# GLU in two passes over z for its first eight banks, and the last output tile in three column pieces with two stores

## What was changed

The first two chunks of the gate matmul are taken together: eight banks each get the matmuls of z's quarters 0, 1 and 2, after a wait for these three alone; then comes the wait for quarter 3, and eight matmuls that finish the eight banks. The other three chunks are as before. The down projection's last tile is computed in column pieces of 512, 256 and 256. Each piece has its own add, its own square sum and its own multiplication by the norm's weights; the first two square sums are added up with epsilon ahead of the third, which enters the root by the activation's scale and bias. The last scaling is done in two halves, by VectorE and by ScalarE, each with a store of its own: one issued by SyncE, one by ScalarE.

```diff
 W_ORDER = [12, 13, 14, 15, 8, 4, 9, 5, 10, 6, 0, 11, 7, 1, 2, 3]
 NWI = 6
 SLOT = {m: n % NWI for n, m in enumerate(W_ORDER)}
+
+
+TAIL = ((0, 512), (512, 768), (768, 1024))
 
 
 class Sig:
...
         RS = [mt("RS%d" % i, [128, NTILE]) for i in range(3)]
         LPR = mt("LPR", [128, 16, NEX])
         LPI = mt("LPI", [128, 16, NEX])
+        PSS = mt("PSS", [128, 8])
         RR = mt("RR", [128, 16])
         F16 = mt("F16", [128, 16])
         NL8R = mt("NL8R", [128, 16])
...
         LDX1 = [sig("ldx1_%d" % i) for i in range(4)]
         STY = [sig("sty%d" % i) for i in range(3)]
         STO = sig("sto")
+        STY2, YOA = sig("stya"), sig("yoa")
         STU, LDU, STZ, LDZ = ([sig("%s%d" % (n, j)) for j in range(4)] for n in ("stu", "ldu", "stz", "ldz"))
         STK, LDT = sig("stk"), sig("ldt")
 
...
                                           tile_position=(64 * g, 0), skip_group_check=True)
                 mm.then_inc(YP.sem, YP.up((j, k)))
 
+            def glu_pair():
+                bb = []
+                for j in range(3):
+                    e.wait_ge(*LDZ[j](7))
+                for q, m in product(range(2), range(4)):
+                    lo, hi = CH5[q]
+                    b = next(eight)
+                    for w in BK.turn(b, ("gl", q, m), SGA, (q, m)):
+                        e.wait_ge(*w)
+                    for k in range(3):
+                        e.matmul(PSUM[:, b, 0:hi - lo], lhsT=WGLU[:, k, m * 128:(m + 1) * 128],
+                                 rhs=MIX[4 + k][:, lo:hi], start=(k == 0), stop=False)
+                    bb.append(b)
+                e.wait_ge(*LDZ[3](7))
+                for (q, m), b in zip(product(range(2), range(4)), bb):
+                    lo, hi = CH5[q]
+                    e.matmul(PSUM[:, b, 0:hi - lo], lhsT=WGLU[:, 3, m * 128:(m + 1) * 128],
+                             rhs=MIX[7][:, lo:hi], start=False, stop=True).then_inc(GL.sem, GL.up((q, m)))
+
             def glu(q):
                 lo, hi = CH5[q]
-                if q == 0:
-                    for j in range(4):
-                        e.wait_ge(*LDZ[j](7))
                 for m in range(4):
                     b = next(eight)
                     for w in BK.turn(b, ("gl", q, m), SGA, (q, m)):
...
             bm(3, 3)
             bm(3, 4)
             e.wait_ge(*LDGLU(3))
-            for q in range(5):
+            glu_pair()
+            for q in range(2, 5):
                 glu(q)
             e.wait_ge(*LDWO(6))
             for t in range(NTILE):
...
             for f in range(1, NF):
                 for q in range(5):
                     gate_up(f, q)
-            for t in range(NTILE):
+            for t in range(NTILE - 1):
                 down(t)
+            t = NTILE - 1
+            for i, (lo, hi) in enumerate(TAIL):
+                b = next(eight)
+                for w in BK.turn(b, ("dn", t, i), Y1V, (t, i)):
+                    e.wait_ge(*w)
+                for f in range(NF):
+                    mm = e.matmul(PSUM[:, b, 0:hi - lo], lhsT=ACT_[f][:, t * 128:(t + 1) * 128],
+                                  rhs=WD[f][:, lo:hi], start=(f == 0), stop=(f == NF - 1))
+                mm.then_inc(DN.sem, DN.up((t, i)))
 
         def scalar(e):
             def sq(ci, t, x, junk):
...
             for f in range(1, NF):
                 for q in range(5):
                     silu(f, q)
-            for t in range(NTILE):
+            for t in range(NTILE - 1):
                 e.wait_ge(*Y1V((t, 1)))
                 sq(2, t, X1R[t % 4][:, :], JNK[:, :])
                 rt(2, t, 1)
+            t = NTILE - 1
+            for i, (lo, hi) in enumerate(TAIL):
+                e.wait_ge(*Y1V((t, i)))
+                e.activation(out=JNK[:, lo:hi], in_=X1R[t % 4][:, lo:hi], func=AF.Square,
+                             accum_out=PSS[:, i:i + 1]).then_inc(SQ.sem, SQ.up((2, t, i)))
+            e.wait_ge(*SQ((2, t, 2)))
+            e.wait_ge(*Y1V("rest"))
+            e.activation(out=PSS[:, 4:5], in_=PSS[:, 2:3], func=AF.Sqrt, scale=1.0 / D, bias=PSS[:, 3:4]).then_inc(
+                RT.sem, RT.up((2, t)))
+            e.wait_ge(*RCP((2, t)))
+            e.wait_ge(*YOV(("g", t)))
+            e.activation(out=YO[t % 3][:, 512:], in_=YO[t % 3][:, 512:], func=AF.Copy, scale=PSS[:, 5:6]).then_inc(
+                YOA.sem, YOA.up(t))
+            e.wait_ge(*YOA(t))
+            e.dma_start(out=y_o[t * 128:(t + 1) * 128, 512:], in_=YO[t % 3][:, 512:]).then_inc(STY2.sem, STY2.up(t, 16))
+            e.wait_ge(*STY2(t))
 
         def vector(e):
             def tt(o, a, b, op, key, *after):
...
                 for q in range(5):
                     act(f, q)
             e.wait_ge(*LDG3(0))
-            for t in range(NTILE):
+            for t in range(NTILE - 1):
                 x = X1R[t % 4]
                 e.wait_ge(*LDX1[t % 4](t))
                 for half in range(2):
...
                     e.wait_ge(*STY[t % 3](t - 3))
                 e.scalar_tensor_tensor(out=YO[t % 3][:, :], in0=x[:, :], scalar=RS[2][:, t:t + 1], in1=G3B[:, :],
                                        op0=MUL, op1=MUL).then_inc(YOV.sem, YOV.up(t))
+            t = NTILE - 1
+            x, y = X1R[t % 4], YO[t % 3]
+            e.wait_ge(*LDX1[t % 4](t))
+            e.wait_ge(*STY[t % 3](t - 3))
+            for i, (lo, hi) in enumerate(TAIL):
+                b = BK.of["dn", t, i]
+                e.wait_ge(*DN((t, i)))
+                e.tensor_tensor(out=x[:, lo:hi], in0=PSUM[:, b, 0:hi - lo], in1=x[:, lo:hi], op=ADD).then_inc(
+                    Y1V.sem, Y1V.up((t, i)))
+                e.wait_ge(*Y1V((t, i)))
+                e.tensor_tensor(out=y[:, lo:hi], in0=x[:, lo:hi], in1=G3B[:, lo:hi], op=MUL).then_inc(
+                    YOV.sem, YOV.up(("g", t) if i == 2 else ("g", t, i)))
+                if i == 1:
+                    e.wait_ge(*SQ((2, t, 1)))
+                    e.tensor_tensor(out=PSS[:, 3:4], in0=PSS[:, 0:1], in1=PSS[:, 1:2], op=ADD).then_inc(
+                        Y1V.sem, Y1V.up("sum"))
+                    e.wait_ge(*Y1V("sum"))
+                    e.tensor_scalar(out=PSS[:, 3:4], in0=PSS[:, 3:4], scalar1=1.0 / D, scalar2=EPS, op0=MUL,
+                                    op1=ADD).then_inc(Y1V.sem, Y1V.up("rest"))
+            e.wait_ge(*RT((2, t)))
+            e.reciprocal(out=PSS[:, 5:6], in_=PSS[:, 4:5]).then_inc(RCP.sem, RCP.up((2, t)))
+            e.wait_ge(*RCP((2, t)))
+            e.wait_ge(*YOV(("g", t)))
+            e.tensor_scalar(out=y[:, 0:512], in0=y[:, 0:512], scalar1=PSS[:, 5:6], scalar2=None, op0=MUL).then_inc(
+                YOV.sem, YOV.up(t))
 
         def gpsimd(e):
             def load_win(n):
...
                         e.wait_ge(*YOV(t - 1))
                     load_x1(t + 3)
                 e.wait_ge(*YOV(t))
-                e.dma_start(out=y_o[t * 128:(t + 1) * 128, :], in_=YO[t % 3][:, :]).then_inc(
+                cs = slice(0, 512) if t == NTILE - 1 else slice(0, D)
+                e.dma_start(out=y_o[t * 128:(t + 1) * 128, cs], in_=YO[t % 3][:, cs]).then_inc(
                     STY[t % 3].sem, STY[t % 3].up(t, 16))
             for t in range(NTILE - 3, NTILE):
                 e.wait_ge(*STY[t % 3](t))
```

More of the change, by code:

```diff
@@ L2 @@
 from contextlib import ExitStack
-from itertools import cycle
+from itertools import cycle, product
 import numpy as np
```

## What the kernel has to compute

```python
z = jax.nn.gelu(y.reshape(bsz, L, W_SSM))                        # W_SSM = 512
gate = jax.nn.sigmoid(z @ w_glu.astype(f32) + b_glu.astype(f32)) # "GLU"
out = (z * gate).astype(u.dtype)
...
x = x + jnp.concatenate([conv_out, ssm_out], axis=-1) @ w_out
hn = rms_norm(x, norm_ffn)
x = x + (jax.nn.silu(hn @ w_gate) * (hn @ w_up)) @ w_down
...
y = rms_norm(x, norm_final)     # x * rsqrt(mean(x*x) + eps) * g
```

## The kernel as it stood

| what | us |
|---|---|
| median of 3 timed runs | 877.5 |
| lowest, highest | 806.17, 921.96 |
| the profiled execution, its own time | 801.08 |
| its span on the slowest core (3) | 799.3 |
| spans of the 8 cores | 795.6 to 799.3 |
| TensorE matmul busy in that span | 731.8 (92%) |
| VectorE, ScalarE, GpSimd busy | 357.4, 242.3, 125.2 |

### Profiler output for the unedited kernel

One profiled execution on the slowest core, in us unless ns is written; L12 is line 12 of the kernel. 1 busy time (PEld: TensorE's weight loads), 2 busy tenths in 40 slices (PEclk: granted clock), 3 DMA queues, 4 the chain that ended last, 5 costly groups with the idle time before them and its releaser, 6 DMA issues.

```text
span 799.3 us, 12410 instructions; the slowest of 8 cores (795.6 to 799.3 us)
## 1 busy us (share of the span) xinstructions
PE 731.8 (92%) x4412; PEld 381.2 (48%) x4412; DVE 357.4 (45%) x514; ACT 242.3 (30%) x488; POOL 125.2 (16%) x152
## 2 busy tenths in 40 slices
PE   0598798897689999999999999999999999999996
PEld 0354464454344555555555555555555444444442
DVE  3899969989427885221222212222122123233322
ACT  5776353444264544111111111111111021111111
POOL 0508598416000000100100001001000000000000
PEclk9999899899989999999999999999999999999999
DMA  8927366239784876332422422423320323333321
GB/s 261 233 80 154 85 118 101 35 104 156 144 259 160 285 214 147 61 59 40 71 48 41 79 41 43 77 40 52 67 41 0 107 105 106 106 106 105 110 100 54
DMA packets 39642, 83.80 MB, mean 105 GB/s; under 512 B 3744, under 2 KB 18080, under 8 KB 39584
## 3 DMA queue, kind: packets, MB, share of 16 engines
q1 hardware_dynamic: 28928, 58.75, 24.0%
q0 software_dynamic: 10368, 24.12, 18.8%
q10 hardware_dynamic: 288, 0.15, 0.1%
HBM read 84.10 MB, written 23.02 MB: 134 GB/s over the span
## 4 chain that ended last, share of the span: by engine, by line
PE 80%; DVE 10%; issue 4%; DMA 3%; POOL 1%; ACT 0%; SPq 0%; DVEq 0%; ACTq 0%; POOLq 0%
PE PSUM L445 40%; PE PSUM L459 20%; PE PSUM L430 7%; PE PSUM L303 7%; PE PSUM L419 2%; DVE S L1083 2%; DVE TB L1008 1%; PE PSUM L283 1%; DMA WIN<-win 1%; DVE CA L1055 1%; DMA PARA<-para 1%; DVE PB L932 1%; DMA MIX<-z_s 1%; PE PSUM L404 1%; PE PSUM L346 1%
## 5 line engine op out<-in xcount | busy, mean ns | idle before, releaser
L445 PE MATMUL PSUM<-XT,WGU 128*128 128x436 bf16 (+1 forms) x1760 | 324.0, 347 | 0.0
L445 PEld LDWEIGHTS PSUM<-XT,WGU 128*128 128x128 bf16 x1760 | 171.9, 98 | 151.0
L1110 DVE TENSOR_TENSOR ACT<-PSUM,SIL 128x436 bf16<-128x436 f32 (+1 forms) x110 | 67.2, 611 | 252.8 <-PE PSUM L445 252.3
L459 PE MATMUL PSUM<-WD,ACT 128*128 128x512 bf16 x748 | 161.6, 379 | 1.0 <-DVE ACT L1110 1.0
L303 PE MATMUL PSUM<-XT,WIN 128*128 128x436 bf16 (+1 forms) x640 | 127.8, 357 | 16.7 <-DVE VX L1033 12.9
L913 ACT ACTIVATE SIL<-PSUM 128x436 f32<-128x436 f32 (+1 forms) x110 | 58.9, 535 | 258.7 <-PE PSUM L445 258.6
L459 PEld LDWEIGHTS PSUM<-WD,ACT 128*128 128x128 bf16 x748 | 73.1, 98 | 89.5 <-issue 1.4
L303 PEld LDWEIGHTS PSUM<-XT,WIN 128*128 128x128 bf16 x640 | 61.8, 100 | 73.7 <-issue 25.0
L1361 POOL DMA_DIRECT2D WGU<-wgu x22 | 11.6, 529 | 347.6 <-PE PSUM L445 256.2
L1342 DVE TENSOR_TENSOR X1R<-PSUM,X1R 128x512 f32<-128x512 f32 x34 | 23.5, 692 | 84.4 <-PE PSUM L459 84.4
L430 PE MATMUL PSUM<-WOUT,MIX 128*128 128x512 bf16 x272 | 61.0, 379 | 0.0
(11 more groups left out here) (150 smaller groups left out, 517.3 us busy)
## 6 DMA issues: line engine op xcount, KB each, us to landing
WGU<-wgu POOLq DMA_DIRECT2D x22, 512.0 KB, 5.3
XR<-x SPq DMA_DIRECT2D x17, 512.0 KB, 11.3
X<-x SPq DMA_DIRECT2D x17, 512.0 KB, 6.7
x_s<-X SPq DMA_DIRECT2D x17, 512.0 KB, 4.4
X1R<-x_s SPq DMA_DIRECT2D x17, 512.0 KB, 4.2
y<-YO SPq DMA_DIRECT2D x17, 512.0 KB, 2.9
WD<-wd POOLq DMA_DIRECT2D x22, 256.0 KB, 6.1
WIN<-win POOLq DMA_DIRECT2D x16, 256.0 KB, 6.5
```

The costliest lines, as they stand in the source:

```text
L445: mm = e.matmul(PSUM[:, b, 0:hi - lo], lhsT=WGU[f % 3][:, gi, k, :], rhs=XT[:, k, lo:hi], start=(k == 0), stop=(k == 7))
L459: mm = e.matmul(PSUM[:, b, :], lhsT=ACT_[f][:, t * 128:(t + 1) * 128], rhs=WD[f][:, half * 512:(half + 1) * 512], start=(f == 0), stop=(f ...
L1110: e.tensor_tensor(out=ACT_[f][:, lo:hi], in0=PSUM[:, b, 0:hi - lo], in1=SIL[(5 * f + q) % 2][:, 0:hi - lo], op=MUL).then_inc(ACV.sem, ACV. ...
```

## Expected

TensorE was taken to bound the kernel, busy nearly without a break from gate matmul to down projection. Gate 4.6 us plus last tile 1.6 us gave 6.2 us (0.8%), from 806.17 to about 800 us; range 791 to 866.

## Timing with the edit

The kernel now needs 0.84% less time.

The changed kernel took 798.99 us (median of 4 runs, 798.06 to 799.67). Its ratio to the kernel before is 0.9916, with a 95% interval of 0.9892 to 0.9940: 0.8% faster. The same pair timed once more, on more runs, gave 0.9937 (0.9923 to 0.9950): 803.33 us before, 798.01 us after, 5.3 us.

What follows compares the result with a forecast made beforehand.

Steps and rivals of the forecast that it cites:

- the likeliest case: Whole kernel: time within 2% of before, chance 0.89; faster by over 2% had 0.06, slower by over 2% had 0.05.
- the gate starts earlier: Wait for reloaded z before the gate matmul: 24 matmuls run before the last quarter lands, starting about 4.4 us sooner.
- what the gate wins for the end: Gate matmul: the earlier start passes through the following stages to the kernel's end, taken as 4.6 us.
- sigmoids that bunch: Gate matmul: the sigmoids come bunched together, which may cost 0.7 us.
- The upper branch: Gate's start: if the clock has not fallen yet when the early start comes, up to 6.5 us are won.
- The last tile: After the last matmul: with 256 columns last, add, square and multiply get shorter, 1.6 us less.
- half-size stores: Kernel's end: storing the last result in halves may give 0.3 us more.
- 22 more weight loads: Down projection's last tile: the added weight loads may take back the 0.3 us from the stores.
- The way to slower: Short pause inside gate matmul holds half clock for 56 matmuls (10 us) and output projection's first 13.8 us: about 823 us.

## Looking back

### Why the prediction was near in the time and off in its terms

**The time.** About 800 us were forecast, and 798.99 measured, a change within 2% as the likeliest case had it. Part of the closeness is luck: the 800 was 806.17, the lowest of three timed runs of before, less a gain of 6.2. The runs of before that the later comparisons rest on took 801.6 to 804.5 us, median 803.3 to 803.4, so the base was nearly 3 us too high, and the gain was about 1 us too large, which cancels part of it. Against 877.5, the median of those three runs, the 800 would read as 9% faster, which nothing in the sum supports. A gain of 5.3 us (0.6%) was measured in the comparison with the more runs (nine of before, five of after) and about 6.8 us (0.8%) in the one with two and four. The range reached up to 866 because the timed runs of before did to 921.96; the changed kernel's four runs lay within 1.6 us.

**Main cause: the gate starts earlier. Right, and measured.** TensorE stood 8.9 us (mean of the cores) for z's reload before the gate matmul, because the first bank needed all four quarters. With three quarters asked for first, it stands 4.6 to 4.8 us. With the two passes over z alone and the last tile as before, the kernel took 798.2 against 803.4 us, 0.6% less; with the new order of matmuls and the new last tile, but all four quarters waited for, it took 802.5, 0.1% less. The prediction had the start earlier by half of the issue time of the sixteen loads of z's last two quarters, 4.4 us; it was 4.2.

**The step that failed: what the gate wins for the end.** The prediction took 4.6 us, by going between 4.4 us (clock at half when the matmuls start early) and 6.5 us (clock not yet fallen, a figure that it does not work out) and taking off 0.7 for sigmoids that bunch. It was 3.2 us: 4.2 less waiting and 1.0 more gate. The upper branch did not occur. On the changed kernel's slowest core the clock stood at full in the pause and was down as the matmuls began (mean 0.58 over the next 3.8 us), and over the eight cores the gate ran at half clock for 3.4 us before and 3.3 to 3.4 after, so the start won 4.2 and no more. And the deduction was too small and had the wrong name. No bank can be finished until the last quarter is in; then all eight are full, and the first sigmoid is what frees one. Ahead of it ScalarE loads a table of 1.28 us, which earlier lay beside matmuls, and TensorE stands for 0.85 us. The gate took 17.4 us instead of 16.4. With the table loaded in ScalarE's idle time TensorE did not stand, and the gate took 16.5.

**The last tile: right in kind, too large in size.** The prediction counted 1.6 us from shorter pieces; 0.3 us more from half-size stores it set against 22 more weight loads. From the last add's start to the last multiply's end it was 1.3 us less, 2.75 instead of 4.05. The add took 0.42 us as forecast (about 0.4), the square 0.42 instead of the forecast 0.35. The multiply's halves took 0.49 us on VectorE and 0.72 on ScalarE (forecast 0.65), but VectorE stood 0.53 us before its half, where it had stood 0.17; what holds it there was not tried. The stores brought nothing: of the two stores of 256 KB, in flight together, the later landed 2.7 us after its issue, and the one of 512 KB had taken 2.6. The Trainium skill ("DMA: Bandwidth & Descriptors", "Anatomy of one DMA — SWDGE (gpsimd) path") splits a transfer that GpSimd issues into about 2 us that are fixed and a part that goes with the bytes; by its rate half the bytes would be 0.6 us less (an estimate). These stores are issued by SyncE and ScalarE, and the two halves together carry as many bytes as the whole, so the runs here do not test it. The down projection, with 22 more matmuls and weight loads, took 0.2 us more. With the last tile changed alone, the kernel took 801.2 against 803.4 us, 0.3% less.

**The way to slower: half clock through the output projection, about 823 us. It did not come.** It was to be brought on by the short pause inside the gate. That pause was 0.85 us, and the clock did not fall to half after it in any of the four profiles that have it. In one of the five profiles with the early start the output projection ran partly at 0.81 and took up to 2.7 us longer on the cores of one die; it was at full clock in the other four.

**What no step had.** One core of one profile was read for a term whose value differs among cores: the wait before the gate was 8.3 to 9.8 us over the eight, and the core shown was the one with the most, and the one with the longest half clock after it (5.4 us, the others 2.8 to 3.3). Such a term is better taken from the mean of the cores. The slowest core's span lay 2 to 3 us above that mean in the timed runs, 2.7 us over nine of before; this spread hides a change of this size in a single pair of profiles (799.3 and 798.1 us).

### What to carry to other kernels

Where a sum over several loaded blocks starts with a wait for all of them, do the blocks that are in for as many accumulators as there are free banks, and ask for the last block late: what is won at most is the time between the landings of the last two blocks, here 4.2 of the 8.9 us. Then look at what the bunched end hits first; here it was a table load, which took back 1.0 us and which one throwaway activation moves into idle time. At this kernel's end the chain from the last matmul to the last store's issue shrank with smaller pieces; the store's own 3 us stayed.

### What the runs showed of the hardware

- A granted clock of 0.81, neither of the two levels 0.5 and 1.0, in one profile of eight: 15.2 us on all cores of one die and 6.3 to 6.9 us on the other, around the end of the gate and the start of the output projection; it cost 2.5 and 0.7 us of the output projection, on the mean of the die.
- Eight cores ran dense matmuls for 326 us at the full granted clock, in all eight profiled executions.
- The half clock that began in or near the wait for z lasted 2.7 to 5.9 us into the gate, differently from core to core of one execution. With all four quarters waited for in the new order, the gate took 17.3 us on the core with 2.8 us of it and 18.6 on the one with 5.9.
- A store of 256 KB took as long from issue to landing (2.7 us) as one of 512 KB (2.6 us), with a second of 256 KB beside it from ScalarE's queue (2.2 us).
